# First value groups in quarters, zero products in TensorE's launch waits, and an earlier third x load

**Trace summary.** The page is one execution under the profiler, slowest core; times in us unless marked ns, Lnnn a source line. Parts: engine busy times, 40 slices in busy tenths (PEclk is TensorE's granted clock), DMA queues, the critical chain, the costliest instruction groups (busy, mean ns, idle before and its releaser), DMA issues.

```text
span 1608.0 us, 29787 instructions; the slowest of 8 cores (1591.4 to 1608.0 us)
## 1 busy us (share of the span) xinstructions
PE 1548.5 (96%) x10436; PEld 911.6 (57%) x10436; DVE 618.4 (38%) x1076; ACT 562.5 (35%) x1164; POOL 204.8 (13%) x319
## 2 busy tenths in 40 slices
PE   3999999999989989999999999999999999999997
PEld 1555555566655657765555566666666666665443
DVE  2665533665442545545244432222222222222253
ACT  3555655675545345544133311111111111111222
POOL 0001000351431101111110000001010100101000
PEclk9999999999999999999999999999999999999999
DMA  8933541567778957779888343434344343536772
GB/s 210 266 97 51 95 66 28 143 133 142 154 163 172 189 114 138 142 138 165 153 143 148 50 112 60 79 60 74 65 67 72 61 78 60 96 69 122 167 243 98
DMA packets 69245, 188.19 MB, mean 117 GB/s; under 512 B 12368, under 2 KB 22864, under 8 KB 64336
## 3 DMA queue, kind: packets, MB, share of 16 engines
q0 software_dynamic: 39824, 118.51, 45.1%
q1 hardware_dynamic: 29280, 67.79, 13.3%
HBM read 278.86 MB, written 22.54 MB: 187 GB/s over the span
## 4 chain that ended last, share of the span: by engine, by line
PE 83%; DMA 9%; ACT 2%; DVE 2%; issue 2%; SPq 1%; POOL 0%; DVEq 0%; ACTq 0%; POOLq 0%
PE dps L662 79%; DMA hgrn_s<-S0f 2%; DMA U<-uph 2%; DMA wu<-wt 1%; DMA xr<-x 1%; DMA xt<-xprev 1%; DMA wu<-w_outt 1%; ACT xs L966 1%; DMA S0f<-shgrn 1%; SPq L1692 1%; DMA xt<-x 1%; PE asc L662 0%; PE aav L662 0%; PE sav L662 0%; PE pu L938 0%
## 5 line engine op out<-in xcount | busy, mean ns | idle before, releaser
L662 PE MATMUL dps<-hT,wu 128*128 128x384 bf16 (+2 forms) x5376 | 926.5, 328 | 1.1 <-DVE qT L1311 0.9
L662 PEld LDWEIGHTS dps<-hT,wu 128*128 128x128 bf16 x5376 | 516.1, 98 | 350.0 <-issue 10.4
L1163 ACT ACTIVATE gt<-dps,cols 128x384 f32<-128x384 f32 x144 | 83.7, 581 | 464.4 <-PE dps L662 464.4
L1604 POOL DMA_DIRECT2D wu<-wt x136 | 74.2, 547 | 954.3 <-PE dps L662 835.1
L1516 DVE SCALAR_TENSOR_TENSOR tt<-gt,dps 128x384 f32<-128x384 f32 x96 | 53.1, 553 | 262.1 <-PE dps L662 262.1
L662 PE MATMUL dps<-wu,merged 128*128 128x512 bf16 x576 | 124.8, 379 | 2.6 <-DVE xr L1525 1.6
L662 PEld LDWEIGHTS dps<-wu,merged 128*128 128x128 bf16 x576 | 56.2, 98 | 71.0 <-issue 3.5
L1514 DVE SCALAR_TENSOR_TENSOR acc<-gt,dps 128x384 f32<-128x384 f32 x48 | 26.5, 553 | 145.8 <-PE dps L662 145.8
L662 PE MATMUL dps<-wu,hT 128*128 128x512 bf16 x288 | 68.7, 394 | 5.0 <-DVE hT L1272 5.0
L662 PE MATMUL dps<-aconv,wu 128*128 128x384 bf16 x384 | 70.3, 326 | 0.0
L662 PE MATMUL dps<-ob,wu 128*128 128x384 bf16 x384 | 70.3, 326 | 0.0
(11 more groups left out here) (204 smaller groups left out, 1563.0 us busy)
## 6 DMA issues: line engine op xcount, KB each, us to landing
wu<-wt POOLq DMA_DIRECT2D x136, 512.0 KB, 6.5
wu<-w_proj POOLq DMA_DIRECT2D x48, 256.0 KB, 5.6
xt<-x SPq DMA_DIRECT2D x9, 1024.0 KB, 11.0
xr<-x SPq DMA_DIRECT2D x9, 1024.0 KB, 9.8
xt<-xprev SPq DMA_DIRECT2D x8, 1024.0 KB, 6.8
S0f<-shgrn SPq DMA_DIRECT2D x32, 256.0 KB, 3.7
hgrn_s<-S0f SPq DMA_DIRECT2D x32, 256.0 KB, 3.8
wu<-w_kv POOLq DMA_DIRECT2D x16, 512.0 KB, 8.2
```

Of the source, the lines that this page charges most:

```text
L662: ins = e.matmul(out=out, lhsT=l, rhs=r, start=(i == 0), stop=(i == n - 1))
L1163: e.activation(out=gt[n % 2], in_=dps[bank_of[d_no[s]]][:, 0:384], func=AF.Tanh, scale=0.5, bias=cols[:, C_BGATE + i * 16 + f:C_BGATE + i ...
L1604: e.dma_start(out=view, in_=src).then_inc(sem, 16)
```

**Old kernel.**

| what | value |
|---|---|
| times of the kernel, two runs | 1605.82 and 1857.49 us |
| profiled execution, its own time | 1609.61 us |
| its span, slowest core (4) | 1608.0 us |
| spans of the eight cores | 1591.4 to 1608.0 us |
| granted TensorE clock of core 4, of core 3 | 0.993, 0.999 |
| TensorE busy, share of the span | 1548.5 us, 96% |
| TensorE busy from 0 to 90 us | 60.48 us |
| mean busy share of the DMA engines, 0 to 70 us by tens | 0.72, 1.03, 0.79, 0.90, 0.95, 0.98, 0.99 |
| 16 transposes of a tile, first and later | 1.87 and 1.06 us |
| third value group to fourth, start to start | 43.08 to 47.42 us |
| scaling of a tile on VectorE, its write to hT | 1.28 and 2.29 us |

**Reference program.**

```python
h = rmsnorm(x, g_pre)                       # x: tokens x 2048
proj = h @ w_in                             # 2048 x (8 * 1024 + 1024 + 3 * 2048)
c_val, c_glu, c_silu, hq, hf, hi, hog, aq, a_silu, gate_logits = split(proj)
...
v = hi.astype(float32)                      # the value of the HGRN2 recurrence: 1024 columns
o, S_new = hgrn2_scan(q, f, v, S0)
...
merged = gt0 * pA + gt1 * pB + gt2 * pC
y = rmsnorm(x + merged @ w_out, g_final)
```

**Patch.** Value groups 0 and 1 are cut into quarters, one for each weight tile, in one new step VS ahead of NT 1. It also holds the transposes of tile 1 (behind two quarters of group 0) and four batches of 16 products of zeros by ones, 128 columns each, into a bank that nothing reads then. 64 more such products stand ahead of the first transposes. The third x load waits for two weight tiles in place of three. Steps NT 1, V(0, 0) and V(0, 1) of TensorE become empty; the order on the other engines stays.

```diff
--- before.py
+++ after.py
@@ -159,6 +159,7 @@
     put("NA", 0)
     put("NA", 1)
     put("NT", 0)
+    put("VS")
     for j in range(9):
         put("NT", j + 1)
         put("NA", 2 if j == 0 else j + 3)
@@ -683,9 +684,50 @@
 
         hv = lambda hh: slice(hh * P, (hh + 1) * P)
 
+        def warm(n):
+
+            for _ in range(n):
+                e.matmul(out=pss[:, 0:P], lhsT=zero_bf, rhs=ones_bf, start=True, stop=True)
+
+        def turn(i):
+            e.wait_ge(nx_dve, i + 1)
+            for k in range(KC):
+                ins = e.transpose(out=tp[i % 2][:, k, :], in_=xn[i % 3][:, k * P:(k + 1) * P], identity=ident_bf)
+            ins.then_inc(nt_pe, 1)
+
+        def quarter(j, q):
+            key = uses[j][q]
+            w = await_w(e, f_loads[key])
+            w_done[f_loads[key]] = (d_pe, last_use[key] + 1)
+            e.wait_ge(ne_dve, j + 1)
+            for k in range(4 * q, 4 * q + 4):
+                ins = e.matmul(out=dps[bank_of[j]], lhsT=hT[:, k, TAIL + j * P:TAIL + (j + 1) * P], rhs=w[:, k % 4, :], start=(k == 0), stop=(k == KC - 1))
+            if q == 3:
+                ins.then_inc(d_pe, 1)
+
         def front(s):
             kind = s[0]
-            if kind == "NT":
+            if kind == "VS":
+                quarter(0, 0)
+                warm(16)
+                quarter(0, 1)
+                warm(16)
+                turn(1)
+                quarter(1, 0)
+                quarter(1, 1)
+                warm(16)
+                quarter(0, 2)
+                quarter(1, 2)
+                warm(16)
+                quarter(0, 3)
+                quarter(1, 3)
+            elif s in (("NT", 1), ("V", 0, 0), ("V", 0, 1)):
+                pass
+            elif s == ("NT", 0):
+                warm(64)
+                e.wait_ge(i_dve, 6)
+                turn(0)
+            elif kind == "NT":
                 i = s[1]
                 e.wait_ge(nx_dve, i + 1)
                 if i >= 2:
@@ -943,7 +985,7 @@
                 e.matmul(out=pss, lhsT=ones_bf, rhs=sq, start=True, stop=True).then_inc(R_pe, 1)
 
 
-        e.wait_ge(i_dve, 6)
+        e.wait_ge(i_dve, 5)
         for s in steps:
             front(s)
 
@@ -1661,7 +1703,7 @@
                 e.dma_start(out=consts[:, P:NCONST], in_=consts_d[:, P:NCONST]).then_inc(c_in, 16)
             if i == 2:
 
-                for u in range(3):
+                for u in range(2):
                     e.wait_ge(w_sem[u], 16)
             if i >= 3:
                 e.wait_ge(nx_dve, i - 2)
```

**Estimate beforehand.** The prediction took the kernel as bound by TensorE, except in its first 75 us, where x and weights come over busy DMA engines. The ninth group gains 1 us: 1605.8 less 1 is about 1605 us, range 1598 to 1611.

**Outcome.** Run time stayed within half a per cent, up by 0.35%.

The changed kernel takes 1612.78 us, median of 41 runs, beside 1607.24 us for the kernel before, median of 40 runs taken together with them. The ratio is 1.0035, with a 95% interval of 1.0024 to 1.0046: slower by about 5.6 us. The profiled execution took 1611.85 us.

What follows compares the result with a forecast made beforehand.

Steps and rivals of the forecast that it cites:

- the start: Whole kernel: the time before the change, taken as 1605.8 us, from which the forecast subtracted 1 us.
- The length of the new step: TensorE, first two value groups: products, zero products, transposes, hT wait and slow start sum to 16.8 us, ending near 40.7.
- The eviction and the norm behind it: ScalarE: evicts group 0 at about 40 us rather than 34.42, with the norm of tile 3 (35.05 before) behind it.
- The start of the third group: TensorE: eviction, norm, scaling and transposes (0.6 + 2.6 + 1.3 + 1.1) put it near 45.4 us.
- The comparison with before: Third value group: said to start 2.3 us later than before, where it started at 43.08 us.
- The pace of the third group: TensorE, value groups from the third on: they follow at 4.35 us each, 45.4 + 6 x 4.35 = 71.5.
- That x would be there in time: Launch: weight loads go out earlier, transfers near 51 us thin out, and all x arrives in time for later groups.
- The gain of 1 us: Ninth value group: starts at 71.5 us, 1 us ahead of 72.48; the rest of TensorE's work keeps that.
- The named way to slower: Launch: later norms of tiles 3 to 5 idle the DMA engines near 40 us, x stays slow; 1611 us.

**Why the prediction was wrong.**

It forecast 1605 us, 1 us below before, in a range of 1598 to 1611; the change made the kernel slower, 1612.78 beside 1607.24 us. Of the 7.8 us between forecast and measurement, 1.4 are the start: it counted from 1605.8 us, the lower of two runs, and the median of 40 is 1607.24. About 5 more are lost in the launch, as follows; the remaining 1.3 are in no step that the runs show.

**The main cause.** The changed kernel evicts the first value group at 39.8 us instead of 32.7 (means of the cores), as its last quarter stands behind most of the second group and the products of zeros. ScalarE works in one fixed order, and in it the norm of the fourth x tile stands behind that eviction, so it starts at 40.3 instead of 33.6 although its data is there (put ahead of the eviction, it starts at 32.7). TensorE, which has the first two groups and the third tile's transposes done by 41.6 us (core 0), then stands for 3.1 us and, after the fourth tile's transposes, 0.8 us more for hT (0.7 to 1.0 over the cores); the third group starts 5.6 us late and takes 5.8 us to its eviction in place of 3.7. With that norm alone put ahead of the eviction, the rest of the change in place, the kernel took 0.9998 of before (0.997 to 1.0025), and the first forget-gate activation fell from 81.4 to 77.6 us; before it was 77.3. With only the norms of the fourth and fifth tiles made late in the kernel before, the ratio was 1.0033 (1.0011 to 1.0055) and the activation came at 81.3. The change itself gives 1.0035.

**The share of the zero products.** With all of them taken out of the changed kernel, the first group was evicted at 37.2 us and the first forget-gate activation came at 79.2: 2.2 of the 4.1 us that the launch loses came back, and the kernel took 1.000 of before (0.9975 to 1.0025). So they help to make the eviction late. The two shares overlap, as either repair shortens the delay of the same norm, and the times cannot divide the loss between them; the launch gets back 3.8 us from the moved norm and 2.2 from the missing products. The earlier third x load alone, in the kernel before, left that activation at 77.3 us.

**The length of the new step was right.** The sum of quarters, zero products, transposes and the wait for hT came to an end near 40.7 us; the last quarter ends at 40.6 on the mean of the cores. The two groups of before ended at 40.2. So the change wins nothing on them: they start 1.6 us earlier (24.2 instead of 25.7), and the zero products and the wait for hT of tile 1 (2.5 to 2.8 us) take that up. Without the zero products they ended at 37.9.

**The eviction and the norm behind it were right too**: near 40 us forecast, 39.8 and 40.3 measured.

**The start of the third group was 1.3 us short**: 45.4 forecast (its terms, counted from 40, give 45.6), 46.7 measured. VectorE scales the fourth tile (1.29 us) before it writes hT of the third (2.29 us), in its own fixed order. The sum ended with the transposes of the fourth tile (1.1 us); what ended last was that write, and the group waited 0.7 to 1.0 us for it behind the transposes.

**The comparison with before was the wrong core.** "2.3 us later than before" set 45.4 against the 43.08 us of core 4, the slowest core of the whole run and the latest at this place. The eight cores of before start the third group between 38.5 and 43.1, on the mean at 41.0. The true delay is 5.6 us. Likewise the first forget-gate activation of core 4 came at 78.8, and the mean at 77.3: 1.5 us of the error.

**The pace of the third group was wrong.** The prediction gave every later group 4.35 us from start to start. The third one took 4.9 to 6.5 us over the cores instead of 3.62, an extra 2.1 us on the mean. From 45 to 50 us the clock granted to core 0 was 0.54, mostly the lower level, 1.2 GHz, after a stretch in which TensorE waited 3.07 and 0.82 us with only 16 transposes between. With the norm moved ahead, where the wait is 1.65 us in one piece, the group took 3.61 us; with the two norms made late in the kernel before, it stood behind a wait of 4.82 us and 16 transposes, and took 5.63 on the slowest core. The Trainium skill, in "TensorE: Matmul & The Clock Gate", section "HAM oscillation — how this bites in real kernels", tells of waits for transfers between bursts of products, after which the next burst starts at the lower clock; by that rule the slow group is a consequence of the wait, and these traces agree.

**That x would be there in time was right.** The later groups followed at 4.35 us, and 3.7 of the 7.8 us lost by 53 us came back by 81. With the norm put first the third group was still 2.9 us late, and all but 0.3 us of that came back: a delay of about 3 us was made good, and this one was larger. The later groups of the changed kernel started from a third group that was later and slower than thought, so the ninth starts at 75.7 us on core 0 and not at 71.5. The gain of 1 us became a loss of 4.1; the three missed steps (the write of hT 1.3, the pace 2.1, the core compared with 1.5 us) add up to 4.9 of the 5.1 between.

**The named way to slower came nearest**, with later norms, idle DMA engines near 40 us (share 0.56 from 30 to 45 us against 0.90) and 1611 us; but it had x as what stays slow, and x was not what held TensorE up, which waited at most 0.8 us from 60 to 76 us.

**What stays open.** From the last forget-gate activation near 370 us to the first output-gate activation near 755 us the kernels need 380.6 to 386.1 us on the mean of the cores, with no order that the change explains (385.1 before, 386.1 changed, 380.6 without zero products; one execution each). So the launch is measured more sharply by its marks than by the kernel's time, and the 1.9 us that the launch without zero products still lacks show in no ratio.

**What to carry to other kernels.**

When the first result of a stage is finished later, look on every other engine at what stands behind its eviction in program order: here a norm that did not need it cost the launch about 4 us, and one moved line took them back. Price such a change against the mean of the cores at that mark, not against the core that happened to end last. Products of zeros between real ones are not free when they run on past the wait that they fill: without them the first two groups of this launch ended at 37.9 us and not at 40.6.

**What the runs showed of the hardware.**

- The 64 zero products at the launch (1.79 to 6.76 us) did not make the first value products fast. The granted clock of core 0 was 0.62 from 10 to 15 us and 0.50 from 15 to 25 us, and the first four products of group 0 took 1.87 us on core 1, the next four 1.03. Without any product of zeros the first eight took 3.17 us on core 7, no slower. What the 64 won came and went before: the 16 transposes behind them took 1.05 us on cores 1 and 7 and 1.17 on core 5 in place of 1.87, on the other five cores nothing was won, and then TensorE stood for 10 to 13 us (on core 0 from 13.5 to 25).
- In the kernel before, group 0 also ran slow (5.57 us), while the windows view gives a granted clock of 1.00 from 25 to 30 us. Its first low value there comes later; in this stretch the duration of the products tells the clock and the column does not.
- Asking for the third x tile one weight tile earlier, alone, brought its norm forward by 1.5 us and pushed the start of the first group back by 2.0, as it waited for its weight tile. The Trainium skill, in "DMA: Bandwidth & Descriptors", section "Issuing engines are not separate DMA queues", says that transfers of different engines share the same 16 DMA engines and interleave; the trace agrees: an earlier load from SyncE made one from GpSimd land later, with the DMA share at 0.99 to 1.02 from 10 to 20 us.
